# Expert results written by one indirect scatter per expert, with the buffer blanked in the first projection

### Which function is being tuned?

```python
def hier_moe(h, w_group, b_group, w_router, b_router, w_gate, w_up, w_down):
    t = h.reshape(-1, shp[-1])                     # 544 tokens x 1024
    ...                                            # top group of 4, then top 2 of its 8 experts
    gates = jnp.einsum('tk,tke->te', wts, jax.nn.one_hot(expert_id, N_EXPERTS, dtype=f32))
    hg = jnp.einsum('td,edf->tef', t, w_gate)      # 32 experts, 1024 -> 256
    hu = jnp.einsum('td,edf->tef', t, w_up)
    hid = jax.nn.silu(hg) * hu * gates[:, :, None].astype(hg.dtype)
    out = jnp.einsum('tef,efd->td', hid, w_down)   # 256 -> 1024
```

### What does the change do?

ScalarE no longer stores the results. GpSimd scatters the 128 partitions of `yo` by one indirect DMA per expert into half rows of 2 KB of `y_rows`; the index of an empty place is out of bounds, so the place is skipped. Routing works out these indices (`half_row`): the token numbers are summed per place, doubled onto both halves of the partitions by two matmuls, and compared. The whole of `y_rows` (48 blocks, 3072 rows of 4 KB) is blanked once, by 24 DMA issues of GpSimd in the first projection, in place of the 8 stores over the spare blocks in the scan phase.

```diff
--- before.py
+++ after.py
@@ -503,6 +503,18 @@
                 if not there:
                     high(0, base + 1)
                 each_round(act, body, lambda part: part.beside)
+
+            if conditioning:
+                blank, blanked = k.sem("blank"), k.sem("blanked")
+
+                @block.gpsimd
+                def _(pool):
+                    nc.gpsimd.memset(k.acc[:, :], 0.0).then_inc(blank, 1)
+                    pool.wait_ge(blank, 1)
+                    for i in range(0, NBLK * CAP, P):
+                        pool.dma_start(k.y_rows[i:i + P, :].rearrange("p (c f) -> p c f", c=2),
+                                       k.acc[:, 0:512].unsqueeze(1).to_broadcast([P, 2, 512])).then_inc(blanked, 16)
+                    pool.wait_ge(blanked, 16 * (NBLK * CAP // P))
 
             for part in parts:
                 if part.beside and len(part.beside) > 2:
@@ -1695,10 +1707,6 @@
                 conv.store(sp)
                 conv.states_may_come(sp)
                 sp.dma_start(sst[:, :, :], io["ssm_state"]).then_inc(s["sload"], 16)
-                sp.wait_ge(s["zeroed"], 1)
-                for i in range(NE * CAP, NBLK * CAP, P):
-                    sp.dma_start(k.y_rows[i:i + P, :].rearrange("p (c f) -> p c f", c=4),
-                                 zeros[:, :].unsqueeze(1).to_broadcast([P, 4, 256])).then_inc(s["stored"], 16)
                 for g in range(2):
                     sp.wait_ge(emptied[g], bank_no["chunk", 3] + 1)
                 sp.dma_start(io["ssm_p"], st[:, 1, :]).then_inc(s["stored"], 16)
@@ -1710,7 +1718,7 @@
                     if b == NB - 3:
                         sp.wait_ge(s["y"], N)
                         out_ahead.load(sp)
-                sp.wait_ge(s["stored"], 16 * (1 + NB - out_ahead.KEPT + OVB * CAP // P))
+                sp.wait_ge(s["stored"], 16 * (1 + NB - out_ahead.KEPT))
                 sp.wait_ge(conv.x_loaded, 16)
                 sp.wait_ge(conv.stored, 16)
 
@@ -2654,6 +2662,7 @@
         self.layer = layer
         self.tok = k.sb(f"route{layer}_tok", [CAP, NBLK], I32, ctx=ctx)
         self.slot = k.sb(f"route{layer}_slot", [P, 2, TT], I32, ctx=ctx)
+        self.half_row = k.sb(f"route{layer}_half_row", [P, NE], I32, ctx=ctx)
         self.weight = k.sb(f"route{layer}_weight", [P, 2, TT], ctx=ctx)
         self.more = k.sb(f"route{layer}_more", [1, 1 + OVB], I32, ctx=ctx)
         self.w = k.sb(f"route{layer}_w", [P, KT, 36], ctx=ctx)
@@ -2670,7 +2679,7 @@
     nc, io = k.nc, k.io
     nm = f"rt{layer}_"
     names = ("iota", "tr", "trc", "lt", "ltc", "lg", "e_in", "e_out", "mask", "rank", "pair", "slots",
-             "own_d", "own_p", "done", "mats", "tok")
+             "own_d", "own_p", "done", "mats", "tok", "sums", "twice")
     s = {n: k.sem(nm + n) for n in names}
     stored = [k.sem(f"{nm}stored{i}") for i in range(TT)]
     with ExitStack() as ctx:
@@ -2686,6 +2695,8 @@
         block_id = sb("block_id", [P, NBLK])
         row_id = sb("row_id", [P, CAP])
         tok_id = sb("tok_id", [P, TT])
+        half_id = sb("half_id", [P, NE])
+        sums = sb("sums", [CAP, NE])
         full = sb("full", [P, MAXQ])
         valid = sb("valid", [P, TT])
         t1, t2, t3, t4 = (sb(f"t{i}", [P, TT, 1]) for i in range(4))
@@ -2726,11 +2737,13 @@
                 own.did(nc.gpsimd.iota(expert[:, :], [[1, NE]], base=0, channel_multiplier=0, **kw))
                 own.did(nc.gpsimd.iota(block_id[:, :], [[1, NBLK]], base=0, channel_multiplier=0, **kw))
                 own.did(nc.gpsimd.iota(row_id[:, :], [[1, CAP]], base=0, channel_multiplier=0, **kw))
+                own.did(nc.gpsimd.iota(half_id[:, :], [[2 * CAP, NE]], base=0, channel_multiplier=2, **kw))
                 own.did(nc.gpsimd.iota(tok_id[:, :], [[P, TT]], base=0, channel_multiplier=1, **kw))
                 own.did(nc.gpsimd.iota(full[:, :], [[CAP, MAXQ]], base=CAP, channel_multiplier=0, **kw))
                 own.step(nc.gpsimd.memset(valid[:, :], 1.0))
                 own.step(nc.gpsimd.affine_select(out=valid[:, :], in_=valid[:, :], pattern=[[-P, TT]], base=T - 1,
                                                  channel_multiplier=-1, compare_op=ALU.is_ge, fill=0.0))
+                own.step(nc.gpsimd.tensor_scalar(half_id[CAP:P, :], half_id[CAP:P, :], float(1 - 2 * CAP), None, ALU.add))
                 own.step(nc.gpsimd.tensor_scalar(tok_id[:, :], tok_id[:, :], -BIG, None, ALU.add))
                 pool.sem_inc(s["iota"], 1)
                 for i in range(TT):
@@ -2798,6 +2811,11 @@
                         last = nc.tensor.matmul(sl_ps[:, :], row_hot[0:m, i, t, :], blk_hot[0:m, i, t, :],
                                                 start=(i == 0 and t == 0), stop=(i == 1 and t == TT - 1))
                 last.then_inc(s["slots"], 1)
+                pe.wait_ge(s["sums"], 1)
+                for h in range(2):
+                    last = nc.tensor.matmul(sl_bank[h * CAP:(h + 1) * CAP, 2 * CAP:2 * CAP + NE], k.ident[0:CAP, 0:CAP],
+                                            sums[:, :], start=True, stop=True, skip_group_check=True)
+                last.then_inc(s["twice"], 1)
 
             @block.scalar
             def _(act):
@@ -2947,6 +2965,7 @@
 
 
                 V.tensor_scalar(r.tok[:, :], sl_ps[:, :], BIG, None, ALU.add).then_inc(s["tok"], 1)
+                V.tensor_copy(sums[:, :], sl_ps[:, 0:NE]).then_inc(s["sums"], 1)
 
                 step(V.tensor_reduce(t1[:, :, :], g4[:, :, :], AX_X, ALU.max))
                 step(V.tensor_reduce(t2[:, :, :], g4[:, :, :], AX_X, ALU.add))
@@ -2957,6 +2976,10 @@
                 step(V.tensor_tensor(t2[:, :, :], t2[:, :, :], g_top[:, :, :], ALU.mult))
                 for i in range(2):
                     own.did(V.tensor_tensor(r.weight[:, i, :], top[i][:, :, 0], t2[:, :, 0], ALU.mult))
+                dve.wait_ge(s["twice"], 1)
+                empty = x32[:, 0, :]
+                step(V.tensor_scalar(empty, sl_bank[:, 2 * CAP:2 * CAP + NE], -0.5, BIG, ALU.is_gt, ALU.mult))
+                step(V.tensor_tensor(r.half_row[:, :], empty, half_id[:, :], ALU.add))
                 step(V.tensor_tensor(cmp_o[:, :, :], block_id[0:1, 0:OVB].unsqueeze(2).to_broadcast([1, OVB, NE]),
                                      ovs[0:1, :].unsqueeze(1).to_broadcast([1, OVB, NE]), ALU.is_ge))
                 step(V.tensor_reduce(more_f[:, 1:1 + OVB].unsqueeze(2), cmp_o[:, :, :], AX_X, ALU.add))
@@ -3061,9 +3084,24 @@
                 slots.load(sp)
 
         def pool_main(pool):
+            def scatter(n):
+                p = n % 2
+                pool.wait_ge(done["yo"], n + 1)
+                nc.gpsimd.indirect_dma_start(out=halves, out_offset=bass.IndirectOffsetOnAxis(
+                                                 ap=r.half_row[:, n:n + 1], axis=0),
+                                             in_=yo[p][:, :], in_offset=None,
+                                             bounds_check=2 * NBLK * CAP - 1, oob_is_err=False).then_inc(put[p], 16)
+
+            halves = k.y_rows.rearrange("r (h d) -> (r h) d", h=2)
             for n in range(2, NE):
                 pool.wait_ge(done["tr"], n - 1)
                 ex.gather(r, n)
+                if n >= 4:
+                    scatter(n - 4)
+            for n in range(NE - 4, NE):
+                scatter(n)
+            for p in range(2):
+                pool.wait_ge(put[p], 16 * (NE // 2))
 
         def tensor_main(pe):
             def turn_tokens(n):
@@ -3141,12 +3179,8 @@
                 p = n % 2
                 act.wait_ge(done["y"], n + 1)
                 if n >= 2:
-                    act.wait_ge(put[p], 32 * (n // 2))
+                    act.wait_ge(put[p], 16 * (n // 2))
                 nc.scalar.activation(yo[p][:, :], y_ps[p][:, :], ACT.Copy).then_inc(done["yo"], 1)
-                act.wait_ge(done["yo"], n + 1)
-                for c in range(2):
-                    act.dma_start(k.y_rows[n * CAP:(n + 1) * CAP, c * 512:(c + 1) * 512], yo[p][64 * c:64 * c + 64, :])\
-                       .then_inc(put[p], 16)
 
             for n in range(NE):
                 act.wait_ge(done["gu"], n + 1)
@@ -3157,7 +3191,7 @@
                     keep_result(n - 1)
             keep_result(NE - 1)
             for p in range(2):
-                act.wait_ge(put[p], 32 * (NE // 2))
+                act.wait_ge(put[p], 16 * (NE // 2))
 
         def block_programs(pass_name, rounds, first, load_slot, w_ready):
```

### Where does the old version spend its time?

The page is one execution under the profiler, slowest core; times in us unless marked ns, Lnnn a source line. Parts: engine busy times, 40 slices in busy tenths (PEclk is TensorE's granted clock), DMA queues, the critical chain, the costliest instruction groups (busy, mean ns, idle before and its releaser), DMA issues. The chain is left out here.

```text
span 1695.9 us, 24959 instructions
## 1 busy us (share of the span) xinstructions
PE 1432.3 (84%) x10119; PEld 1052.7 (62%) x10119; DVE 638.0 (38%) x1230; ACT 451.1 (27%) x750; POOL 218.7 (13%) x354
## 2 busy tenths in 40 slices
PE   5999889988799878898499988739999849998873
PEld 2999644467498433897355545339999736554433
DVE  4322366642345666733411111153255441111115
ACT  4211355622234523422211110142234221110012
POOL 0000122300013333000111110050000011111004
PEclk8999999998999777898699999959999869999995
DMA  7222596779731503222999999932232399999984
GB/s 306 75 86 97 202 368 249 272 272 360 290 133 49 204 1 143 90 79 102 402 382 388 378 386 395 360 107 68 82 100 79 120 405 384 383 389 395 387 305 158
DMA packets 133591, 399.71 MB, mean 236 GB/s; under 512 B 15842, under 2 KB 67682, under 8 KB 110690
## 3 DMA queue, kind: packets, MB, share of 16 engines
q1 hardware_dynamic: 114370, 359.01, 56.1%
q10 hardware_dynamic: 11488, 21.24, 3.5%
q0 software_dynamic: 7616, 17.84, 3.4%
HBM read 368.72 MB, written 37.19 MB: 239 GB/s over the span
## 5 line engine op out<-in xcount | busy, mean ns | idle before, releaser
L3086 PE MATMUL ex_gups<-ex_gu,ex_he 128*64 128x256 f32 x1536 | 183.5, 393 | 30.6 <-DMA ex_gu<-in_moe_w_up 27.7
L3086 PEld LDWEIGHTS ex_gups<-ex_gu,ex_he 128*64 128x64 f32 x1536 | 110.8, 141 | 88.7 <-DMA ex_gu<-in_moe_w_up 30.8
L3131 DVE TENSOR_TENSOR ex_hid<-ex_sg,ex_gups 128x128 f32<-128x128 f32 x64 | 18.4, 288 | 289.6 <-ACT ex_sg L3155 289.6
L3104 PE MATMUL ex_yps<-ex_dn,ex_hid_t 128*64 128x512 f32 x512 | 123.9, 604 | 0.9 <-DMA ex_dn<-in_moe_w_down 0.4
L2995 POOL DMA_INDIRECT ex_hg<-h_rows,route_tok x64 | 60.8, 949 | 418.6 <-PE ex_trps L3076 409.8
L225 PE MATMUL sc_ps<-h_hi,sc_hi 128*128 128x272 f32 x352 | 101.7, 289 | 0.5 <-PEq L3328 0.5
L225 PE MATMUL sc_ps<-hT_r,sc_hi 128*128 128x272 f32 x352 | 100.9, 287 | 0.0
L225 PE MATMUL sc_ps<-h_hi,sc_w_r 128*128 128x272 f32 x352 | 100.7, 286 | 0.0
L3155 ACT ACTIVATE ex_sg<-ex_gups 128x128 f32<-128x128 f32 x64 | 17.7, 277 | 272.6 <-PE ex_gups L3086 272.6
L3145 ACT ACTIVATE ex_yo<-ex_yps 128x512 f32<-128x512 f32 x64 | 38.2, 597 | 184.8 <-PE ex_yps L3104 184.8
L3124 DVE COPY ex_he<-ex_trps 128x512 f32<-128x512 f32 x64 | 44.3, 692 | 65.8 <-PE ex_trps L3076 65.8
(11 more groups left out here) (540 smaller groups left out, 3366.3 us busy)
## 6 DMA issues: line engine op xcount, KB each, us to landing
ex_dn<-in_moe_w_down SPq DMA_DIRECT2D x64, 1024.0 KB, 26.4
ex_gu<-in_moe_w_gate SPq DMA_DIRECT2D x48, 1024.0 KB, 24.8
ex_gu<-in_moe_w_up SPq DMA_DIRECT2D x48, 1024.0 KB, 26.8
ada_rest_w<-in_ada_w SPq DMA_DIRECT2D x40, 1024.0 KB, 6.5
as_pages<-in_cache_kT SPq DMA_DIRECT2D x32, 512.0 KB, 6.2
as_pages<-in_cache_v SPq DMA_DIRECT2D x32, 512.0 KB, 5.5
y_rows<-ex_yo ACTq DMA_DIRECT2D x128, 128.0 KB, 7.1
qkv_w<-in_mix_w_in SPq DMA_DIRECT2D x12, 1024.0 KB, 5.1
```

Source lines behind the costliest of these rows:

```text
L3086: last = nc.tensor.matmul(gu_ps[64 * q:64 * q + 64, :, :], he[n % 2][:, j, :], ex.gu[n % G][:, :, j, q * P:(q + 1) * P], start=(j == 0), s ...
L3104: last = nc.tensor.matmul(y_ps[n % 2][64 * c:64 * c + 64, :], hid_t[:, m * CAP:(m + 1) * CAP], ex.dn[n % S][:, m, c * 512:(c + 1) * 512], ...
L3131: nc.vector.tensor_tensor(hid[:, :], sg[:, :], gu_ps[:, 1, :], ALU.mult).then_inc(done["hid"], 1)
```

### How fast was the old version?

| | |
|---|---|
| median of three runs | 1697.44 us (1691.22 to 1702.63) |
| profiled execution | 1697.64 us, its span 1695.9 us |
| busy, share of the span | PE 84%, PEld 62%, DVE 38%, ACT 27%, POOL 13% |
| DMA | 399.71 MB, mean 236 GB/s; HBM read 368.72 MB, written 37.19 MB |

### What was expected?

Bytes through the full DMA queues were taken to set the expert loops' end, while blanking loads the first projection, where TensorE is busy. 1697.4 - 14 (empty places) + 7 (blanking) = 1690 us, range 1674 to 1710.

### Did it help?

Run time went up by 1.3%.

The changed kernel takes 1717.87 us (median of 4 runs, 1717.03 to 1721.65) against 1695.62 us for the kernel before in the same comparison: a ratio of 1.0134 with a 95% interval of 1.0109 to 1.0159. It is slower, and the time lies above the predicted range. The profiled execution took 1717.64 us, with a span of 1715.9 us against 1695.9 us.

What follows compares the result with a forecast made beforehand.

Steps and rivals of the forecast that it cites:

- Blanking in the projection: First projection: 12.6 MB of blanking, 32 us at 388 GB/s, shares the DMA engines with the weight loads; priced at 7 us lost.
- some three loads: First projection: some three weight loads would run two or three times as long beside the blanking, priced at 7 us.
- The ends of the loops: Last scatter of an expert loop: one GpSimd issue and its landing instead of two ScalarE issues, taken as even.
- The bytes of the empty places: Expert loops: at least 3.9 MB a layer no longer written, 20 us for both layers, 14 us after the skipped places' cost.
- the loops run at full DMA engines: Expert loops: the 16 DMA engines are full, share 1.02 early and 1.01 late, so bytes through the queues set the end.
- skipped places appear as small packets: Expert loops, software queue: 7616 packets, more than its 4352 gathered rows, so skipped places were read as small packets.
- a third of the gain: Expert loops: a third of the 20 us gain goes to the small packets of skipped places, leaving 14 us.
- the division by the total rate: Expert loops: 3.9 MB a layer at 388 GB/s gives 10 us a layer, 20 us for both.
- The added routing operations: Routing: the few added operations cost well below 1 us and run beside the first gathers.
- The removed zero stores: Scan phase: the 4.2 MB of zero stores taken out there lie beside slack.
- The strongest way to slower: Blanking delays five or more loads by 5 us each, skipped places cost as much as written ones: about 1720 us.

### Why was the prediction wrong?

The change was forecast to make the kernel about 7 us faster, 1690 us, in a range of 1674 to 1710. It took 1717.87 us, 1.3% more than before. The main cause is the blanking of the result buffer in the first projection, which lost 13.2 us there; next come the ends of the two expert loops, 5.3 and 5.7 us, where a drain of GpSimd now stands between the last result and the combine phase. The expert loops themselves won 2.3 us where 14 were forecast. Measured by how far the forecast was off, the order is another: the loops by 11.7 us, their ends by 11.0, the blanking by 6.2.

**Blanking in the projection: forecast 7 us, measured 13.2 us.** The mechanism was named rightly, weight loads that share the DMA engines with 12.6 MB of stores, but its cost was mis-sized. The forecast had some three loads run two to three times as long. In the trace two loads took 18.3 and 17.6 us, where a load took about 5 before, and a third 6.3. The first of the long ones made ScalarE wait 17.71 us, where such waits had been about 5 us, and TensorE stood still for 10.6 us; the second did not stop TensorE. Between 62.5 and 80 us the queues moved 1474 packets of 4096 bytes for the blanking (160 ns each) and 1079 of 1024 bytes for the weights (47 ns each): in number of packets not far apart, but 6.04 MB against 1.10 MB. The weights got 15% of these bytes, with packets a quarter as long. The Trainium skill ("DMA: Bandwidth & Descriptors", section "Queues, rings and completion order") says that each DMA engine takes turns between its queues a packet at a time, where a packet is typically some 9 to 17 descriptors. The trace agrees as far as the counts are within 1.37 to 1 while the bytes are 5.5 to 1; whether the packets that the profile counts are those of that rule, no run here shows. The remaining 2.6 us fit the clock: when TensorE went on at 84.9 us, after the standstill, the granted clock was 0.50 of full speed, the 1.2 GHz level. From 80 to 100 us it did 102 products in 15.13 us, where the pace before, 162 in 20.00 us, would have given 122 (20 products, 2.5 us). With the same 12.6 MB stored by SyncE in the scan phase, the projection took 140.7 us, as before the change, and the kernel 1702.4 us, 15.5 us less. That run shows that the blanking as it stood cost the 13.2 us. It moved the stores to another queue and to packets of 1024 bytes as well, so the sharing by packets is argued from the counts and was not tried by itself.

**The ends of the loops: forecast even, measured +5.3 and +5.7 us.** The forecast compared one GpSimd issue with two ScalarE issues and stopped at the landing of the last write. The landing is indeed no problem: it came 2.66 us after the issue, against 2.89 us from the first of ScalarE's last two issues before the change. What was missed is the end of GpSimd's block. GpSimd reads the number of spare blocks in use and drains, 5.12 us, before the engines may pass to the combine phase. Before the change GpSimd's last DMA in the loop was a gather some 30 us earlier, so that its drain, 8.68 us then, was hidden. With the last two results stored by ScalarE as before and all others scattered, the ends took 6.8 and 5.8 us and the kernel 1705.3 us, 12.6 us less. Why the drain takes so long after an indirect DMA was not tried.

**The bytes of the empty places: forecast 14 us won, measured 2.3 us.** That the loops run at full DMA engines, and that skipped places appear as small packets, was right. That a third of the gain would go to these packets was wrong: a pair of skipped half rows takes 9.1 ns, where a packet of 4096 bytes on the same queue takes 189 ns. The step that failed is the division by the total rate, 3.9 MB at 388 GB/s. It took that rate as unchanged, and the saved bytes as coming off all 16 engines alike. Neither held.

The larger part went to the weights' own packets, which took 1.7 to 2.7% longer in the changed kernel: in 200 us of a loop the average engine saved 8.1 us, and 4.3 us of this in layer 0, 3.4 in layer 1, were used up so. Scaled to both loops, that is an estimate of 10 of some 20 us saved. Early in the loop the rate was 376 GB/s, where it had been 385, at the same share of 1.02. That was measured; its cause stays open.

The other part is uneven engines. An expert's tokens fill its places from the first one up, so the low places are written in nearly every expert and the high ones in few. The trace does not name the engine of a packet; that engines which serve the low places save least is inferred from what follows. Over the last 14 experts of each loop the first share of an expert's gate and up weights landed 3.8 to 8.8 us earlier than before, the last share only 0.4 to 1.5 us earlier (layer 1, expert 29: 207.7 against 215.7 us, and 228.1 against 228.8 us after the first gate product), and TensorE waits for the last. With the places of every other expert mirrored, the same number of bytes was written from other partitions; the time from the first to the last share fell from 17.4 and 18.2 us to 11.7 and 12.8, about what it was before the change, and the loops became 3.8 and 2.8 us shorter.

**What held.** The added routing operations cost nothing that shows: the stretch from the start of routing to the first gate product was 48.9 us in both layers, against 49.5 and 48.9. The removed zero stores lay beside slack: with all 12.6 MB stored there in their place, the stretch from the projection to the routing did not get longer (592.9 us against 601.3). The strongest way to slower that the forecast named, five or more loads delayed and skipped places as dear as written ones, was priced at about 1720 us. That the time came out near it is luck: one load stopped TensorE and not five, and skipped places were cheap. With the blanking moved, the last two results stored by ScalarE and the places mirrored, all in one kernel, it took 1684.4 us against 1696.9 us for the kernel before, a ratio of 0.9938 (0.9914 to 0.9962); its loops were 9.5 us shorter. So the idea of not writing empty places was sound, though the loops gave back about half of what the saved bytes promised by the rate.

### What carries over to other kernels?

Bytes that are saved on only some of the DMA engines bring little until the fullest engine has less to do: look at when the first and the last of the 16 engines' shares of a load land, and spread what is skipped. Even then do not divide saved bytes by the rate: here about half of the saved time went to longer packets of the transfers that were left. A bulk store beside a stream of loads with shorter packets can take most of the bytes, so put it where the loads have slack for a transfer several times as long. Before moving a last store to GpSimd, look at what its block still does after it; the last few transfers can stay on another engine.

### What was not expected of the hardware?

- GpSimd's drain at the end of an expert loop, after an indirect DMA, took 5.05 to 8.68 us in the traces here; ScalarE's, at the same place, took at most 0.08 us.
- In the scatter a place that is skipped costs almost nothing, 9.1 ns for a packet of 8 bytes that stands for two half rows, and two written half rows of neighbouring partitions went out as one packet of 4096 bytes.
- Beside a queue of 4096-byte packets, a queue of 1024-byte packets got 15% of the bytes (1.10 against 6.04 MB in 17.5 us).
